# A routed mixture of experts: tokens gathered once, scattered in the block between experts, and a 32-token form with two contraction parts and two column halves

**Profile.** The page is one execution under the profiler, slowest core; times in us unless marked ns, Lnnn a source line. Parts: engine busy times, 40 slices in busy tenths (PEclk is TensorE's granted clock), DMA queues, the critical chain, the costliest instruction groups (busy, mean ns, idle before and its releaser), DMA issues.

```text
span 2000.6 us, 27713 instructions
## 1 busy us (share of the span) xinstructions
PE 1872.0 (94%) x11005; PEld 1313.5 (66%) x11006; DVE 509.1 (25%) x1131; ACT 279.6 (14%) x517; POOL 351.7 (18%) x215
## 2 busy tenths in 40 slices
PE   7999799989999899999978899998999989999986
PEld 5888588877777688888863587753444436555543
DVE  1794734110000285333332100011100110101111
ACT  2204212010000311423021000010000100010002
POOL 2709910059996000000000000000000000000000
PEclk8999899999999999999989899998999989999998
DMA  9645533157765344333458976669998899999994
GB/s 388 252 152 209 194 127 119 64 227 263 269 250 189 147 148 147 126 106 106 168 231 354 420 319 253 253 265 421 420 389 293 329 421 419 420 371 422 422 422 180
DMA packets 73845, 533.87 MB, mean 267 GB/s; under 512 B 8320, under 2 KB 8320, under 8 KB 8960
## 3 DMA queue, kind: packets, MB, share of 16 engines
q1 hardware_dynamic: 67680, 489.72, 62.2%
q0 software_dynamic: 5760, 41.95, 5.7%
q10 hardware_dynamic: 288, 0.50, 0.1%
HBM read 531.08 MB, written 1.05 MB: 266 GB/s over the span
## 4 chain that ended last, share of the span: by engine, by line
PE 81%; DMA 7%; SPq 4%; DVE 4%; ACT 2%; issue 2%; POOL 1%; ACTq 0%; DVEq 0%
PE ps L657 21%; PE ps L1012 12%; PE ps L720 8%; PE ps L729 7%; PE ps L1139 6%; PE ps L1047 6%; SPq L485 4%; PE ps L740 4%; PE ps L1155 3%; DMA ring<-in_moe_units 3%; PE ps L1075 3%; PE ps L955 2%; DMA sq<-in_moe_units 1%; DMA xc<-in_moe_units 1%; PE ps L1105 1%
## 5 line engine op out<-in xcount | busy, mean ns | idle before, releaser
L657 PE MATMUL ps<-hT,ring 128*128 128x256 f32 x2048 | 454.3, 383 | 5.0 <-ACT hT L1262 5.0
L657 PEld LDWEIGHTS ps<-hT,ring 128*128 128x128 f32 x2048 | 389.8, 192 | 61.9 <-issue 8.3
L576 POOL TENSOR_TENSOR aring<-aring,ccol 128x2048 f32<-128x2048 f32 x40 | 145.0, 3625 | 236.3 <-ACT hT L1262 162.6
L729 PE MATMUL ps<-hT,ring 128*128 128x256 f32 x704 | 156.7, 384 | 4.0 <-ACT hT L1262 4.0
L582 POOL TENSOR_TENSOR aring<-aring 128x1024 f32<-128x1024 f32 x80 | 149.5, 1869 | 6.3
L729 PEld LDWEIGHTS ps<-hT,ring 128*128 128x128 f32 x704 | 135.0, 193 | 22.8 <-issue 4.4
L1012 PE MATMUL ps<-ring,proj 128*64 128x256 f32 (+2 forms) x1144 | 131.6, 362 | 3.6 <-DMA ring<-in_moe_units 3.6
L1886 DVE TENSOR_TENSOR proj<-proj,ps 128x256 f32<-128x256 f32 (+2 forms) x28 | 14.6, 521 | 379.8 <-PE ps L1012 379.8
L1012 PEld LDWEIGHTS ps<-ring,proj 128*64 128x64 f32 (+2 forms) x1144 | 74.8, 132 | 55.3 <-issue 33.0
L1616 DVE SCALAR_TENSOR_TENSOR misc<-cpad,par,misc 128x256 f32<-128x256 f32 x240 | 102.7, 505 | 0.0
L1267 ACT ACTIVATE proj<-ps 128x512 f32<-128x512 f32 x64 | 38.2, 596 | 328.8 <-PE ps L657 328.8
(11 more groups left out here) (347 smaller groups left out, 2086.2 us busy)
## 6 DMA issues: line engine op xcount, KB each, us to landing
ring<-in_moe_units SPq DMA_DIRECT2D x144, 1024.0 KB, 17.0
ring<-in_dense_units SPq DMA_DIRECT2D x121, 1024.0 KB, 5.0
aring<-in_moe_units SPq DMA_DIRECT2D x48, 1024.0 KB, 17.3
proj<-in_moe_units SPq DMA_DIRECT2D x48, 1024.0 KB, 18.7
aring<-in_ada_units POOLq DMA_DIRECT2D x40, 1024.0 KB, 6.2
extra<-in_moe_units SPq DMA_DIRECT2D x24, 1024.0 KB, 16.6
xc<-in_moe_units SPq DMA_DIRECT2D x24, 1024.0 KB, 20.6
misc<-in_moe_units SPq DMA_DIRECT2D x24, 1024.0 KB, 19.7
```

What stands on the lines that cost most here:

```text
L576: last = g.tensor_tensor(w, w, ccol[:, :].unsqueeze(2).broadcast_to([P, KT, 256]), ALU.mult)
L657: last = mm(ps[:, n % 2, j * SEQ:(j + 1) * SEQ], wide(s)[:, k, j * P:(j + 1) * P], hT[:, k, :], start=(k == 0), stop=(k == KT - 1))
L729: last = mm(ps[:, j, c0:c0 + n], wide(w)[:, k, j * P:(j + 1) * P], x_src[:, k, 0:n], start=(k == 0), stop=(k == KT - 1))
```

**Timings so far.**

| what | value |
|---|---|
| median of 3 executions | 2001.78 us (2000.38 to 2004.81) |
| the profiled execution's own time | 2002.5 us |
| its span | 2000.6 us |
| PE busy | 1872.0 us, 94% |
| mean DMA rate over the span | 267 GB/s |
| mean granted TensorE clock | 0.967 of full |

**Task.**

```python
def _moe(h, router_w, router_b, wg, wu, wd):
    logits = (h @ router_w + router_b).astype(jnp.float32)
    top_v, top_i = lax.top_k(logits, MOE_TOPK)           # 2 of 8 experts
    top_w = jax.nn.softmax(top_v, axis=-1)
    gates = jnp.sum(top_w[..., None] * jax.nn.one_hot(top_i, N_EXPERTS), axis=-2)
    out = jnp.zeros_like(h)
    for e in range(N_EXPERTS):                           # wg, wu: 1024 x 3584, wd: 3584 x 1024
        out = out + gates[..., e:e + 1] * _swiglu(h, wg[e], wu[e], wd[e])
    return out
```

**Change tried.** All tokens are gathered once, before the first expert: a token holds two of 512 slots, sorted by expert, and 16 matmuls of 512 columns write all slots to `xg_all`. Between experts VectorE copies a window of it to `xg`. The scatter matrix is made on VectorE from broadcast rows, and the four scatter steps are done together in the block between experts, into PSUM banks 4 to 7. The routing makes more sums, tables and eight small row matmuls. The 32-token form uses two contraction parts by two column halves.

```diff
-            mm(ps[:, 1, 0:8], striu[:, :], mask[:, 0, :], start=True, stop=True)
-            ...
+            lower = [(ones, below[:, t, :]) for t in range(TT)]
+            token_sums(0, lower + [(striu, mask[:, 0, :])])
+            token_sums(8, lower + [(ones, mask[:, 0, :]), (striu, mask[:, 1, :])])
+            token_sums(16, lower)
+            token_sums(24, [(ones, mask[:, t, :]) for t in range(TT)]).then_inc(cum_s, 1)
...
-            gather(CF0 + C_BASE - 1, SEQ)
+            for m in range(KT):
+                ...
+                for t in range(TT):
+                    pe.wait_ge(p_s, t + 1)
+                    last = mm(ps[:, 6 + m % 2, :], h_tm[:, t, m * P:(m + 1) * P], p_all[:, t, :],
+                              start=(t == 0), stop=(t == TT - 1))
+                last.then_inc(c_s, 1)
+            for values, bank in ((token_slot, 3), (token_gate, 2)):
+                ...
+                        last = mm(ps[:, bank, c0:c0 + P], values[:, pick, t:t + 1].broadcast_to([P, P]), ident[:, :],
+                                  start=True, stop=True)
...
-            def gather_next(following, count):
-                ...
+            def scatter_done(following, coming, done):
+                pe.wait_ge(pg_s, 2 * following)
+                pe.wait_ge(cf_s, following * PER + CF0 + C1 - PER)
+                pe.wait_ge(ye_s, following + 1)
+                by_rows(pe, done, scatter)
...
 # 32-token form, gate and up
-                                last = mm(ps[n * k:n * (k + 1), bank, :], xg[:, 4 * h + k, 0:n], w[:, k, :],
-                                          start=(h == 0), stop=(h == 1))
+                                for c in range(2):
+                                    r0 = n * (2 * (k % 2) + c)
+                                    last = mm(ps[r0:r0 + n, bank, 0:SEQ], xg[:, 4 * h + k, 0:n],
+                                              w[:, k, SEQ * c:SEQ * (c + 1)],
+                                              start=(h == 0 and k < 2), stop=(h == 1 and k >= 2))
 # sum and turn
-                            for j in range(4):
-                                last = mm(ps[:, 4 + g % 2, c0 + j * n:c0 + (j + 1) * n],
-                                          part[:, g % 2, j * P:(j + 1) * P], stk[:, :], start=True, stop=True)
+                            for j in range(2):
+                                last = mm(ps[:, 4 + g % 2, c0 + 2 * j * n:c0 + 2 * (j + 1) * n],
+                                          part[:, g % 2, j * P:(j + 1) * P], stk2[:, :], start=True, stop=True)
...
 # every form, inside an expert
-                        if 1 <= g <= 4:
-                            scatter_before(g - 1)
+                        if g == 1:
+                            banks_merged()
-                    prepare(n)
...
-            expert_loop(pe, expert, gather_next)
+            expert_loop(pe, expert, scatter_done)
 # VectorE
-                    for m in range(KT):
-                        dve.wait_ge(c_s, following * PER + C1 + KT + 2 + m - PER)
-                        v.tensor_copy(xg[:, m, 0:width], ps[:, 6 + (m + 1) % 2, 0:width]).then_inc(cf_s, 1)
+                    first = dve.value_load(first_slot[0:1, ds(following, 1)], min_val=0, max_val=5 * P - width)
+                    v.tensor_copy(xg[:, :, 0:width], xg_all[:, :, ds(first, width)]).then_inc(xg_s, KT)
+                by_rows(dve, coming, tokens)
+                for step in range(4):
+                    merge(step, following * PER + (C1 - PER))
```

More of the change, by code:

```diff
@@ L133, in trunk @@
         stk = sb("stk", [P, QUARTER])
+        stk2 = sb("stk2", [P, HALF])
+        row_of = sb("row_of", [P, 4])
+        slot_of_row = sb("slot_of_row", [P, 4, EXPERTS])
+        token_slot = sb("token_slot", [P, 2, TT])
+        token_gate = sb("token_gate", [P, 2, TT])
+        first_slot = sb("first_slot", [1, EXPERTS], i32)
         modc = sb("modc", [P, 48])
@@ L171, in trunk @@
         ysb = proj[:, 8:16, :].rearrange("p (t a) n -> p t (a n)", t=TT)
[L172 to L175, removed]
+        xg = hT
+        h_tm = proj[:, 0:8, :].rearrange("p (t a) n -> p t (a n)", t=TT)
+        xg_all = proj[:, 16:36, :].rearrange("p a n -> p (a n)").rearrange("p (k n) -> p k n", k=KT)
         pgT = proj[:, 36:38, :]
@@ L178, in trunk @@
         hst = proj[:, 42:46, :].rearrange("p (b j) n -> p b (j n)", b=2)
+        p_all = proj[:, 38:42, :].rearrange("p (t a) n -> p t (a n)", t=TT)
+        slots = proj[:, 42:44, :].rearrange("p a n -> p (a n)")
+        slot_rows = proj[:, 46:48, :]
+        gate_rows = cbm.rearrange("p g t n -> p (g t n)").rearrange("p (a n) -> p a n", a=2)
         o_tm = proj[:, 24:32, :].rearrange("p (t a) n -> p t (a n)", t=TT)
@@ L320, in trunk @@
         p_s = sem("gather_matrix")
+        xg_s = sem("expert_tokens_ready")
+        row_s = sem("token_rows_mm")
+        rows_s = sem("token_rows_ready")
+        gate1_s = sem("token_gates_ready")
+        pk_s = sem("scatter_picks")
         pg_s = sem("scatter_matrix")
@@ L444, in expert_loop @@
                     by_size(eng, coming, place)
-                    between(following, coming)
+                    between(following, coming, on(past))
                     eng.br(head)
@@ L459, in expert_loop @@
                     ahead = eng.mark_branch_hint_location()
-                    after = expert(n, e, before)
+                    after = expert(n, e)
                     nc.regs_mov(past, count)
@@ L962, in _ @@
[L962 to L978, removed]
@@ L980, in gather_next, with token_sums @@
-            def gather_next(following, count):
[L981 to L987, removed]
+            below = rt[:, 13, :, :]
+            def token_sums(c0, terms):
+                for i, (weights, values) in enumerate(terms):
+                    last = mm(ps[:, 1, c0:c0 + EXPERTS], weights[:, :], values, start=(i == 0), stop=(i == len(terms) - 1))
+                return last
@@ new lines, in _ @@
+            lower = [(ones, below[:, t, :]) for t in range(TT)]
[3 more added lines that the diff above has]
+            token_sums(24, [(ones, mask[:, t, :]) for t in range(TT)]).then_inc(cum_s, 1)
+            C1, PER = 2 * KT, KT
+            pe.wait_ge(htm_s, TT)
+            for m in range(KT):
+                if m >= 2:
+                    pe.wait_ge(cf_s, CF0 + KT + m - 1)
+                for t in range(TT):
[3 more added lines that the diff above has]
+                last.then_inc(c_s, 1)
@@ new lines, in _ @@
+            for values, bank in ((token_slot, 3), (token_gate, 2)):
+                if bank == 2:
+                    pe.wait_ge(gate1_s, 1)
+                for pick in range(2):
+                    for t in range(TT):
+                        c0 = (TT * pick + t) * P
+                        last = mm(ps[:, bank, c0:c0 + P], values[:, pick, t:t + 1].broadcast_to([P, P]), ident[:, :],
+                                  start=True, stop=True)
+                last.then_inc(row_s, 1)
+            pe.wait_ge(rk_s, 1)
@@ new lines, in scatter @@
+            def scatter(n):
+                for step in range(4):
+                    for c in range(2):
+                        m = step + 4 * c
+                        dst = ps[:, 4 + 2 * (step // 2) + c, (step % 2) * SEQ:(step % 2 + 1) * SEQ]
+                        if n == HALF:
+                            r0 = HALF * c
+                            mm(dst, ysb[r0:r0 + HALF, 0, step * P:(step + 1) * P], pgT[r0:r0 + HALF, 0, :],
+                               start=True, stop=True).then_inc(c_s, 1)
+                            continue
+                        for st in range(n // P):
+                            last = mm(dst, ysb[:, st, m * P:(m + 1) * P], pgT[:, st, :],
+                                      start=(st == 0), stop=(st == n // P - 1))
+                        last.then_inc(c_s, 1)
@@ L989, in expert @@
+            def scatter_done(following, coming, done):
[3 more added lines that the diff above has]
+                by_rows(pe, done, scatter)
+            def expert(n, e):
                 E0, S0, W0, L0 = e * UNITS, e * GE, e * (3 * GE), e * (4 * GE)
@@ L1104, in down_quarter @@
                                     r0 = n * (2 * c + i)
-                                    last = mm(ps[r0:r0 + n, 2, :], hmt[:, g % 2, (2 * h + i) * n:(2 * h + i + 1) * n],
+                                    last = mm(ps[r0:r0 + n, 2, :], hmt[:, g % 2, (2 * i + h) * n:(2 * i + h + 1) * n],
                                               w[:, i, 512 * c:512 * (c + 1)],
@@ L1171, in weights_stationary @@
                     return after
[L1173 to L1187, removed]
                 if n == QUARTER:
@@ L1191, in expert @@
                 return rows_stationary(n) if n <= P else weights_stationary(n)
-            expert_loop(pe, expert, gather_next)
+            expert_loop(pe, expert, scatter_done)
             last_count = pe.value_load(cnt[0:1, EXPERTS:EXPERTS + 1], min_val=0, max_val=SEQ)
```

(126 more changed lines are left out.)

73 lines of the change are left out of this document (23 added, 50 removed).

**Estimate beforehand.** Small experts were taken to wait for weights, large ones to be bound by TensorE. The terms +6.5 - 15.5 + 6 + 1 - 1 - 1.5 gave 4.5 us less, 1997.3 us, with a range of 1990 to 2004.5 us.

**After the run.** The edit hardly moved the run time (+0.45%).

The changed kernel takes 2010.81 us (median of 10 executions, 2006.88 to 2015.87) against 2001.95 us for the kernel before (10 executions): a ratio of 1.0045, with a 95% interval of 1.0033 to 1.0056. It is slower by 9 us, where 4.5 us less was forecast. The profiled execution took 2013.28 us, with a span of 2011.5 us and a mean granted clock of 0.958.

The account below looks back on a forecast made before the run.

Parts of the forecast that it names:

- The 32-token form: Inside the 32-token experts, which have slack behind the DMA: the new split was given nothing.
- the gather: In the blocks between experts: its removal wins 4.5 to 7.1 us, against a wait for copied rows and the scatter.
- the three blocks from a 32-token expert to a large one: Into the second, fourth and sixth expert: gains of about 5.5, 5.5 and 4.5 us, entered as 15.5 us.
- the removed inner scatter and matrix turn: Inside the large experts: the scatter and the turning of its matrix go, counted within the small-to-large gains, without a separate size.
- Between the 96-token expert and the next: Block from the 96-token expert to a small one: a gain of 1 us.
- Routing ahead of the first expert: Ahead of the first expert, with the DMA idle: added routing comes out in full, 6 to 7 us, entered as 6.5.
- The small sums: In the routing ahead of the first expert: six more small sums add about 2.6 us.
- The first gather: Ahead of the first expert: matmuls of 512 instead of 256 columns, together with the row matmuls, add 3 us.
- the way to the other side: Ahead of the first expert: VectorE's longer chain and TensorE's lower clock cost 14 us, time 2005 us; slower overall had chance 0.19.
- After the 160-token expert: Block from the 160-token expert to a small one: a loss of 6 us.
- After the 128-token expert: Block from the 128-token expert to a small one: a loss of 1 us.
- The end: Behind the last load: a gain of about 1.5 us, with steps no longer alternating between TensorE and VectorE.

**Why the prediction was wrong.**

**The main cause.** The forecast took the gather out of the blocks between experts and counted its 4.5 to 7.1 us as won, less the scatter. In the three blocks from a 32-token expert to a large one (of 160, 128 and 96 tokens) that time was not the gather's to give: TensorE was also loading the instructions of the next expert's form, which the gather hid, and which the forecast put at nothing. With the gather gone, TensorE stood still for 4.59, 4.59 and 3.11 us in these blocks, and they took 7.4, 7.9 and 7.8 us where they had taken 7.1, 7.2 and 6.0. Together with the large expert that follows, the three were forecast to win 15.5 us and lost 0.4 us between them. That is a miss of 16 us, more than the whole distance of 13.5 us between forecast and result.

The proof is a pair of kernels that differ in hints alone, a hint being a mark ahead of a branch that names its target. In both, every form ends with its own scatter and branches straight to the next form. Without a hint for that branch the time is 2012.76 us and the ratio to the kernel before that of the changed kernel, 1.0045. With the hint ahead of the last products it is 1994.41 us, ratio 0.9956. Then the three blocks, each with the large expert behind it, take 190.9, 151.2 and 126.2 us where they had taken 197.4, 159.1 and 131.1 in the kernel before, and 195.9, 159.3 and 130.7 without the hint. That is 19 us less than before, even more than the 15.5 us that were forecast: the removed work was not overpriced, and the missing step was what ran underneath it. The Trainium skill, "Runtime: NRT & Kernel Launch", section "Instruction fetch mechanics", says that a taken branch to code outside the engine's window makes it fetch the target page before it can go on; the trace agrees, with one packet of 0.02 MB on an instruction queue about 3 us ahead of the first product in every one of these blocks of the changed kernel.

In two of the three blocks the wait could have been read from the chain before. Behind the gathers in front of the experts of 128 and 96 tokens it had "issue" of 1.09 and 0.89 us, time in which TensorE waited for nothing that the profile shows:

```profile
1418.01 1.09 issue
1419.09 20.86 PE ps L1012 x48
...
1657.61 0.89 issue
1658.50 4.47 PE ps L1012 x56
```

Such a block may be bounded by something other than the engine's last work, and taking work from it then wins only what lies beyond the bound. The forecast passed over these rows, as if that wait would go with the gather. In front of the 160-token expert the gather itself ended last, and only the packet on the instruction queue, 4.8 us ahead of the product, showed what lay beneath it.

**The clock.** I left it out of the blocks. During the wait the granted clock falls from 1.00 to 0.50, and the next expert starts there: 3.1 us more in the first 256 records of the 160-token expert, 2.1 us more in the first 48 of the 128-token one. This ate most of what the removed inner scatter and matrix turn gave back in those experts (0.6 and 1.2 us were left of about 3.5 each). Between the 96-token expert and the next, TensorE waited 3.2 us while ScalarE copied the finished rows, and then ran the scatter at the lower clock, 6.57 us where the same scatter took 3.71 after 128 tokens. There 1 us was forecast as won and 2.4 us were lost.

**Routing ahead of the first expert.** The direction was right: the weight loads stand still there, so all of it came out. The size was not: 9.4 us against 6.5. The small sums took 4.87 us against 2.3, as forecast. The first gather took 15.45 us against about 10.5 with its last copy, and the row matmuls 1.78: 6.7 us, where the forecast gave 3 to both. I had priced a 512-column matmul at one record of the trace, about 0.6 us (the prediction does not show this working). But such a product shows as two records, and 16 records, eight products, take 6.87 us, that is 0.86 us a matmul; and the gather's first ones ran at a granted clock of 0.50. What I had named as the way to the other side, 14 us of routing, did not happen, though the time passed the 2005 us that it gave.

**After the 160-token expert.** Forecast 6 us lost, measured 6.3: a wait of 3.1 us, most of it for the copied rows, and 8.86 us of scatter in the block, which had run inside an expert that waits for weights. After the 128-token expert 1 us was forecast as lost; the block grew by 0.3 us, and with the expert behind it 0.6 us were won.

**The 32-token form.** Forecast to be worth nothing; with the old form alone put back the kernel took 2013.25 us, ratio 1.0042 instead of 1.0045.

**The end.** Forecast 1.5 us won, measured 5.4: the scatter in one piece takes 2.83 us where four steps alternating with VectorE took 7.8 us. Here the forecast had the cause and too small a size.

**What to carry to other kernels.**

Before you count a removed operation as time won, ask what else runs beneath it, and in a program with branches the loading of the next code is one such thing: look for "issue" behind the operation and for packets on the instruction queues beside it. If code is chosen by a branch at run time, give a hint ahead of the last work before the branch, and look in the trace whether the packet comes there, and no second one behind that work. A hint is no sure gain: of the two arrangements tried here one won 18 us and one nothing. After a stretch in which TensorE stands still, price the next work at the lower clock.

**What the runs showed of the hardware.**

- A first product that waited for instructions started 2.9 to 3.0 us after the packet on the instruction queue (read in steps of 0.1 us), in the kernel before, the changed one and the experiments alike, with the DMA engines at least 98% busy with weights.
- A hint can be spent for nothing: with the hint moved from the block between experts into the forms and the block kept, a packet still came behind the scatter, at 1143.0, 1426.5 and 1665.0 us, and the waits were 4.58, 4.50 and 3.02 us against 4.59, 4.59 and 3.11 without the move.
- After standing still for 4.6 us, until 1147.8 us, TensorE resumed at a granted clock of 0.50; the windows show 0.76 between 1153 and 1155 us and 1.00 between 1155 and 1157 us.
